# Modulation chunks scaled by ScalarE and summed by GpSimd, at new places in the weight queue and among TensorE's products

**Profiler page.** One profiled execution on the slowest core, in us unless ns is written; L12 is line 12 of the kernel. 1 busy time (PEld: TensorE's weight loads), 2 busy tenths in 40 slices (PEclk: granted clock), 3 DMA queues, 4 the chain that ended last, 5 costly groups with the idle time before them and its releaser, 6 DMA issues.

```text
span 1236.4 us, 18138 instructions
## 1 busy us (share of the span) xinstructions
PE 1151.8 (93%) x7409; PEld 884.5 (72%) x7409; DVE 612.0 (49%) x873; ACT 466.6 (38%) x769; POOL 338.7 (27%) x212
## 2 busy tenths in 40 slices
PE   8996699997969999695999999999999999999996
PEld 8985687897958878584888888656666566666664
DVE  6985547677584478248956565322222222222323
ACT  6651034632333363254355643323222222232322
POOL 1359960089830076949600000000000000000000
PEclk9998899998979999797999999999999999999999
DMA  9833331455644556455454656999999999999994
GB/s 329 278 137 136 137 111 34 144 198 201 218 163 174 197 165 243 136 203 184 159 204 151 251 211 255 417 426 424 422 421 424 422 422 425 423 422 424 423 422 205
DMA packets 82698, 332.01 MB, mean 269 GB/s; under 512 B 4555, under 2 KB 6926, under 8 KB 66110
## 3 DMA queue, kind: packets, MB, share of 16 engines
q1 hardware_dynamic: 81236, 328.43, 68.5%
q0 software_dynamic: 1088, 2.34, 0.9%
q10 hardware_dynamic: 298, 0.11, 0.0%
HBM read 329.83 MB, written 1.05 MB: 268 GB/s over the span
## 4 chain that ended last, share of the span: by engine, by line
PE 69%; POOL 13%; DVE 7%; DMA 6%; issue 2%; ACT 1%; SPq 1%; DVEq 0%; POOLq 0%; ACTq 0%
PE bank L1080 16%; PE bank L436 9%; PE bank L437 9%; PE bank L438 9%; PE bank L1099 8%; POOL ring L2592 8%; POOL ring L2596 5%; PE bank L1070 4%; DMA ring<-in_w_exp_down 3%; DMA ring<-in_w_ada 2%; DVE ring_r L1795 2%; DVE arena L1875 1%; DMA ring<-in_w_in 1%; PE bank L1127 1%; PE bank L1128 1%
## 5 line engine op out<-in xcount | busy, mean ns | idle before, releaser
L1795 DVE TENSOR_TENSOR ring_r<-ring,arena_r 128x2048 fp32r<-128x2048 f32 x93 | 222.8, 2404 | 166.5 <-ACT arena_r L1300 165.2
L1300 ACT ACTIVATE arena_r<-ring 128x2048 fp32r<-128x2048 f32 x93 | 177.3, 1916 | 225.1 <-PE bank L438 117.6
L2592 POOL TENSOR_SCALAR ring<-ring,small 128x512 f32<-128x512 f32 x96 | 181.4, 1907 | 219.2 <-DMA ring<-in_w_ada 194.1
L438 PE MATMUL bank<-arena_r,actT_r 128*128 128x512 f32 x384 | 150.7, 393 | 0.0
L436 PE MATMUL bank<-arena_r,tok_r 128*128 128x512 f32 x352 | 141.7, 403 | 2.4 <-DVE ring_r L1795 1.7
L2596 POOL TENSOR_TENSOR ring<-ring 128x512 f32<-128x512 f32 x84 | 141.1, 1703 | 2.9
L437 PE MATMUL bank<-ring_r,tok_r 128*128 128x512 f32 x352 | 138.4, 393 | 0.0
L2416 DVE TENSOR_TENSOR arena<-bank,arena 64x512 f32<-64x512 f32 x62 | 42.7, 688 | 175.3 <-PE bank L1099 174.6
L436 PE MATMUL bank<-tok_r,arena_r 128*128 128x256 f32 x352 | 100.5, 285 | 1.8 <-DVE actT_r L1812 1.2
L438 PE MATMUL bank<-tok_r,ring_r 128*128 128x256 f32 x352 | 99.2, 282 | 0.0
L437 PE MATMUL bank<-actT_r,arena_r 128*128 128x256 f32 x352 | 99.2, 282 | 0.0
(11 more groups left out here) (422 smaller groups left out, 1893.2 us busy)
## 6 DMA issues: line engine op xcount, KB each, us to landing
ring<-in_w_in SPq DMA_DIRECT2D x22, 2048.0 KB, 8.6
ring<-in_w_exp_down SPq DMA_DIRECT2D x22, 2048.0 KB, 21.3
ring<-in_w_exp_gate SPq DMA_DIRECT2D x21, 2048.0 KB, 22.0
arena<-in_w_exp_up SPq DMA_DIRECT2D x21, 2048.0 KB, 23.6
ring<-in_w_ff SPq DMA_DIRECT2D x16, 2048.0 KB, 8.6
ring<-in_w_ada SPq DMA_DIRECT2D x12, 2048.0 KB, 8.0
arena<-in_w_exp_gate SPq DMA_DIRECT2D x11, 2048.0 KB, 21.6
arena<-in_w_exp_down SPq DMA_DIRECT2D x10, 2048.0 KB, 21.2
```

The lines of the kernel that those rows point to most:

```text
L438: return mm(o, l[1], r[0], start=False, stop=stop)
L1300: A(hi, w, ACT.Copy).then_inc(S["w_high"], 1)
L1795: TT(half(i, ringR)[0], w, hi.bitcast(fp32), ALU.subtract).then_inc(S["w_rest"], 1)
L2592: i = nc.gpsimd.tensor_scalar(w[:, k, :], w[:, k, :], cs[:, k:k + 1], None, ALU.mult)
```

**Timings so far.**

- median of 3 runs: 1238.4 us (1237.07 to 1241.25)
- profiled execution: 1238.16 us, span 1236.4 us
- busy TensorE, VectorE, ScalarE, GpSimd: 1151.8, 612.0, 466.6, 338.7 us
- mean granted TensorE clock: 0.965 of full speed
- chain that ended last, by engine: TensorE 69%, GpSimd 13%, VectorE 7%, DMA 6%

**Computes.**

```python
x = first_block(x, ...)          # u @ w_in, attention + gated delta rule, @ w_out, relu(z)^2 FFN
# second block
mod = (jnp.dot(jax.nn.silu(c), w_ada[l]) + b_ada[l])[:, None, :]
sh1, sc1, g1, sh2, sc2, g2 = jnp.split(mod, 6, axis=-1)
h = rmsnorm(x, norm_mix[l]) * (1.0 + sc1) + sh1
proj = jnp.dot(h, w_in[l])       # retention and differential attention follow
...
x = x + g1 * jnp.dot(merged, w_out[l])
h2 = rmsnorm(x, norm_ffn[l]) * (1.0 + sc2) + sh2
x = x + g2 * hierarchical_moe(h2, ...)   # 32 experts
return rmsnorm(x, norm_final)
```

**Modification.** Ten of the twelve modulation chunks are scaled by ScalarE (`ada_scaled`), at places written into its stream; chunks 0 and 4 stay with GpSimd, which adds for all twelve. Each chunk's load and TensorE's `ada(c)` get new places: chunk 4 goes from the first FFN product into the first block's attention stage, 7 to 9 from the second block into the second FFN product. The parts of the second output chunk (`F0 + 2`, `F0 + 3`) are split earlier. `turns` replaces the sum of bank uses, since three `ada` calls name their bank.

```diff
-        ADA_FF1 = {3: 4, 6: 5, 7: 6}
-        ADA_STEP = {1: 7, 3: 8, 5: 9, 7: 10, 9: 11}
+        ADA_BY_POOL = (0, 4)
+        ADA_FF1 = {2: 5, 5: 6}
+        ADA_FF2 = {0: 7, 3: 8, 6: 9}
+        ADA_STEP = {3: 10, 5: 11}
+        ADA_Z = {1: 5, 6: 6, 12: 7}
+        ADA_HALF = {("ff2", 3, 0): 8, ("ff2", 6, 0): 9}
+        ADA_TURN = {0: 10, 3: 11}
...
-        ADA_BEHIND = {("win", 2): (0,), ("win", 6): (1, 2, 3), ("ff1", 3): (4,), ("ff1", 5): (5,), ("ff1", 7): (6,),
-                      ("win2", 1): (7,), ("win2", 3): (8,), ("win2", 5): (9,), ("win2", 7): (10,), ("win2", 9): (11,)}
+        ADA_BEHIND = {("win", 2): (0,), ("win", 6): (1, 2, 3, 4), ("ff1", 2): (5,), ("ff1", 5): (6,), ("ff2", 0): (7,),
+                      ("ff2", 3): (8,), ("ff2", 6): (9,), ("win2", 2): (10,), ("win2", 4): (11,)}
...
-            def ada(c):
-                pe.wait_ge(S["pool_step"], POOL_BIAS + 4 * (c + 1))
+            def ada(c, b=None):
+                pe.wait_ge(S["pool_step"], 1 + 3 * (c + 1) + sum(x <= c for x in ADA_BY_POOL))
...
-            ada(0)
...
                 if l == 0:
                     split_product("win", 6, "dg")
                 elif l == 1:
+                    ada(0)
+                elif l == 2:
                     ada(1)
-                elif l == 2:
                     att_turn()
                 elif l == 3:
-                    ada(2)
                     att_scores((0, 1))
                 else:
+                    ada(2)
                     att_scores((2, 3))
...
+            ada(4)
...
+                if c in ADA_FF2:
+                    ada(ADA_FF2[c], turns[0] % 8)
...
+            def ada_scaled(c):
+                n = place[("ada", c)]
+                act.wait_ge(S["c_silu"], 1)
+                act.wait_ge(w_in[n % NR], 16 * (n // NR + 1))
+                w = weights("ada", c)
+                for k in range(KT):
+                    i = A(w[:, k, :], w[:, k, :], ACT.Copy, scale=cs[:, k:k + 1])
+                i.then_inc(S["c_silu"], 1)
...
+            ada_scaled(1)
             act.wait_ge(S["a_ss"], 4)
...
+            ada_scaled(2)
             for t in range(T):
                 bk = wait_full(act, f"aT0{t}")
                 done(A(v3(aqkT[0], 4)[:, :, t * P:(t + 1) * P], v3(bk[:, :], 4), ACT.Copy, scale=qg8), f"aT0{t}")
+            ada_scaled(3)
...
                 done(A(zr[:, (c % 2) * 512:(c % 2 + 1) * 512], bk[:, :], ACT.Relu), f"z{c}")
+                if c in ADA_Z:
+                    ada_scaled(ADA_Z[c])
...
                 w_high(i)
+                if halves[i] in ADA_HALF:
+                    ada_scaled(ADA_HALF[halves[i]])
...
+                if s in ADA_TURN:
+                    ada_scaled(ADA_TURN[s])
...
             def ada(c):
                 n = place[("ada", c)]
-                pool.wait_ge(w_in[n % NR], 16 * (n // NR + 1))
                 w = weights("ada", c)
-                for k in range(KT):
-                    i = nc.gpsimd.tensor_scalar(w[:, k, :], w[:, k, :], cs[:, k:k + 1], None, ALU.mult)
-                chain(pool, i, "pool_step")
+                if c in ADA_BY_POOL:
+                    pool.wait_ge(w_in[n % NR], 16 * (n // NR + 1))
+                    for k in range(KT):
+                        i = nc.gpsimd.tensor_scalar(w[:, k, :], w[:, k, :], cs[:, k:k + 1], None, ALU.mult)
+                    chain(pool, i, "pool_step")
+                else:
+                    scaled[0] += 1
+                    pool.wait_ge(S["c_silu"], scaled[0])
```

More of the change, by code:

```diff
@@ L167, in program @@
         states = [KBE[:, 0:512], AT[:, 0:512]]
-        POOL_BIAS = 1
         dsq = [KB, KBE]
@@ L359, in program @@
         last_job = {}
-        uses, where, base = [0] * 8, {}, [0] * 8
+        uses, where, base, turns = [0] * 8, {}, [0] * 8, [0]
         def job(name):
-            return job_at(name, sum(uses) % 8)
+            turns[0] += 1
+            return job_at(name, (turns[0] - 1) % 8)
         def job_at(name, b):
@@ L424, in wait_actT @@
                     wait_read(pe, f"{name}{j}")
-            def ada(c):
-                pe.wait_ge(S["pool_step"], POOL_BIAS + 4 * (c + 1))
+            def ada(c, b=None):
+                pe.wait_ge(S["pool_step"], 1 + 3 * (c + 1) + sum(x <= c for x in ADA_BY_POOL))
                 w = weights("ada", c)
-                bk = begin(f"mod{c}")
+                bk = begin(f"mod{c}") if b is None else begin_at(f"mod{c}", b)
                 for j in range(4):
@@ L1466, in _ @@
             o_scale(0)
+            w_high(F0 + 2)
             o_copy(2)
+            w_high(F0 + 3)
             o_high(0)
@@ L1470, in _ @@
             o_scale(1)
-            w_high(F0 + 2)
-            w_high(F0 + 3)
             o_high(1)
@@ L1971, in _ @@
                         TT(q, q, bc(a_rs[:, xt * AH:(xt + 1) * AH], AD), ALU.mult).then_inc(S["a_qn"], 1)
-                    mod_cols(0)
                     for t in range(T):
@@ L1979, in _ @@
                     tt(v3(KBE, 8), v3(KB, 8), bc(edec, P), ALU.mult)
+                    mod_cols(0)
+                elif l == 2:
                     mod_cols(1)
-                elif l == 2:
                     for t in range(T):
@@ L1986, in _ @@
                 elif l == 3:
-                    mod_cols(2)
                     largest_score(range(4))
                 elif l == 4:
+                    mod_cols(2)
                     largest_score(range(4, 8))
@@ L2083, in _ @@
             o_rest(0)
+            w_rest(F0 + 2)
             o_squares(1)
             o_tokens(1)
+            w_rest(F0 + 3)
+            o_rest(1)
+            mod_cols(4)
             for c in range(4):
@@ L2088, in _ @@
             step(STT(sc1, modc[:, 8:16], 1.0, col("nmix", 0, 8), ALU.add, ALU.mult))
-            w_rest(F0 + 2)
-            w_rest(F0 + 3)
-            o_rest(1)
             def add_x(n, c, t):
@@ L2146, in _ @@
                 w_rest(i)
+                x = i - NH - F1 - 16
+                if x % 2 and x // 2 in ADA_FF2:
+                    mod_cols(ADA_FF2[x // 2])
             def add_ff(j):
@@ L2583, in _ @@
             nc.gpsimd.memset(bias[0:C, :, 256:256 + C], NEG).then_inc(S["bias_masked"], 1)
-            steps["pool_step"] = POOL_BIAS
+            steps["pool_step"] = 1
+            scaled = [1]
             def ada(c):
                 n = place[("ada", c)]
-                pool.wait_ge(w_in[n % NR], 16 * (n // NR + 1))
                 w = weights("ada", c)
-                for k in range(KT):
-                    i = nc.gpsimd.tensor_scalar(w[:, k, :], w[:, k, :], cs[:, k:k + 1], None, ALU.mult)
-                chain(pool, i, "pool_step")
+                if c in ADA_BY_POOL:
[6 more added lines that the diff above has]
+                    pool.wait_ge(S["c_silu"], scaled[0])
                 for n in (4, 2, 1):
@@ L2600, in _ @@
             pool.wait_ge(S["dscaled"], 4)
-            for c in range(4):
+            for c in range(5):
                 ada(c)
@@ L2608, in _ @@
             pool.dma_start(rowsB[:, 0:16], g["const"][:, o + P:o + P + 16]).then_inc(S["fold_in"], 16)
-            for c in range(4, 12):
+            for c in range(5, 12):
                 ada(c)
```

**After the run.** The edit saved 5.5% of the run time.

The changed kernel took 1171.6 us (median of 4 runs, 1167.08 to 1172.47), against 1239.2 us for the kernel before (median of 4). The ratio is 0.945, 95% interval 0.942 to 0.948. The profiled execution has a span of 1169.4 us, 67.0 us less than before.

A forecast was written before the change was run, and what follows sets the result against it. The prediction took TensorE to bound the kernel up to about 700 us, standing for GpSimd where the change acts. Its sum was 1238 - 55 - 18 - 2 = 1163 us, 8 times in 10 between 1140 and 1190.

The forecast's parts named there:

- The main mechanism: GpSimd's path per modulation chunk: change takes 15.3 us from it, so a chunk is ready some 17 us after load, not 27.
- the waits: TensorE's modulation products standing for GpSimd's last addition: 55 of the 65.1 us expected to go.
- the clock: TensorE's granted clock, 0.83 to 0.91 in the windows with these waits: 18 us of 25 us counted as coming back.
- the third: Earlier parts of the second output chunk: 2 us gained at most.
- room on ScalarE: ScalarE, busy 25 to 40% of the windows with these waits, can take eight copies a chunk, 4 to 5 us.
- some 17 us from the load: Modulation chunks: each ready some 17 us after its load, not 27.
- some wait stay at the first chunks or near chunk 11: TensorE's modulation products: what stays of the 65.1 us after 55 us go is some wait there.
- the way to a slower kernel: ScalarE, in order, stands for a chunk's load ahead of splits TensorE needs; near 1255 us; chance of slower 0.03.
- The expert stage moved forward whole: Expert stage behind the dense part: a stream of loads starting when slots are freed, so it moves forward whole.

**Why the prediction came out as it did.**

The time of 1171.6 us lies in the forecast range of 1140 to 1190 us and 8.6 us above the forecast 1163 us. The main mechanism was right, but the sum lacked waits that the change brought with it: of the three terms of the sum the waits gave 5.2 us less than forecast, the clock 1.3 us less, and the third nothing.

**The main cause: a shorter path from a chunk's load to its sum took away TensorE's waits for GpSimd.** Before, seven modulation products stood 65.1 us for GpSimd's last addition; after, none stands for it. That it is the shorter path, and not the new places by themselves, two runs show: with the new places but GpSimd scaling all chunks, 45.0 us of these waits stayed and the kernel took 1227.4 us; with the old places but ScalarE scaling ten chunks, 24.2 us stayed and it took 1198.1 us, beside 1236.1 us for the kernel before. Of these 24.2 us, 17.5 us are at the two chunks that GpSimd still scales; at the other ten, 47.1 us fell to 6.7. So the places alone are worth 9 us, the scaling by ScalarE alone 38 us, and both together 65 to 68 us.

Of the 45.0 us that the places alone leave, 28.5 us fall on chunks 5 to 9, which share one ring slot at the new places: with GpSimd scaling, the loop of load, scaling, adding and product takes 42 to 45 us for a chunk, more than the products that TensorE has between two such places; with ScalarE scaling, the chunks come every 35 to 37 us, at the pace of TensorE's own products. The other 16.5 us fall on chunks 1 and 3, which GpSimd works off behind others, 21 to 23 us each. With the path short the places gain more: from the scaling alone to both together TensorE's waits fall by 13.5 us net of the new ones, and its busy time by 12.5 us.

**Cost of ScalarE's scaling.** The prediction estimated 4 to 5 us for a chunk and room on ScalarE. The eight scalings of a chunk took 5.0 us, 0.71 us each with overlap, and ScalarE is busy 44% of the span. From the start of its scaling to its sum a chunk from 5 on took 17 to 20 us, where the prediction had some 17 us from the load.

**The step that missed: that 55 us of the 65.1 us of waiting would be gained.** The prediction let some wait stay at the first chunks or near chunk 11, for GpSimd. There it was too cautious: none of TensorE's products stood for GpSimd any more. But it left out of the sum that a modulation chunk also holds its ring slot until its product, and that ScalarE, in order, stands for the weights that are loaded there next. Of this came a new wait of 10.7 us at chunk 10. It belongs to the place and not to the scaling: at the new places with GpSimd scaling all chunks it was 10.2 us. The prediction had named a standing of ScalarE, but for a modulation chunk's own load, and only as the way to a slower kernel. With chunk 10's product moved one step ahead the wait fell to 2.0 us and the kernel took 1159.5 us. A second new wait, 4.2 us for VectorE's rest of a weight, follows in the chain on the load of chunk 7 and its scaling, then on 22.6 us of VectorE's work without a gap, and on a sine and a split by ScalarE, which stood 11.1 us for that work; it wasn't tried by itself, so its cause stays open.

All of TensorE's waits between 60 and 760 us went from 69.5 to 19.7 us, 49.8 us less and not 55. That the two are so near is in part luck: 10 us of waiting for GpSimd that the prediction kept did not stay, and 14.9 us of new waits that it lacked came in.

**The clock was a real term and nearly the size foreseen.** Before, TensorE's granted clock was 0.83 to 0.91 on average in the windows that held most of its waits for GpSimd, a mixture of its two levels, 1.2 and 2.4 GHz, and rose to 1.00 where the waits went. TensorE's busy time, with the same 7,409 matmuls, fell from 1151.8 to 1135.1 us: 16.7 us, where 18 were forecast. The Trainium skill, "TensorE: Matmul & The Clock Gate", Part 1, says that the throttled state is the default and activity releases it. The trace agrees: after the change the only windows between 60 and 700 us below 1.00 (0.93 and 0.90) are those that hold the two new waits, and with chunk 10's product one step ahead they were at 0.97 and 1.00. So a wait of TensorE costs more than its length: with that edit the two new waits fell by 8.7 and 1.8 us, and TensorE's busy time by another 2.3 us, together 12.8 of the 13.8 us by which the span fell.

**The earlier parts of the second output chunk were worth nothing.** The prediction gave them 2 us at most. With ScalarE's two parts and the first of VectorE's two put back, and nothing else, the kernel took 1170.4 us, no slower.

**The expert stage moved forward whole,** as foreseen: from the router's first product to the end it took 469.8 us before and after.

The sum that came out: 49.8 us of waits and 16.7 us of busy time are 66.5 of the 67.0 us by which the span fell, beside 75 us forecast.

**What to carry to other kernels.**

Work of a side engine whose result TensorE takes in program order is priced by the whole way from the free buffer to the result, load included, against the products that lie between two such results: here a loop of 42 to 45 us a chunk kept TensorE waiting and one of 35 to 37 us did not, and the new places alone gained 9 us while the loop was the longer one. When such a wait goes, look at what else the buffer holds up: here the next load into the slot, and behind it the in-order engine that splits it, became the next wait. And count the clock with each wait that goes: here 16.7 us of busy time came back beside 49.8 us of waiting.

**What the runs showed of the hardware that was not expected.**

The same addition on GpSimd took between 1.26 and 3.36 us (median 1.31) in the changed kernel. Seven of them took 8.9 us for chunk 3 (from 130.9 us), where VectorE worked mostly on PSUM operands, and 12 to 15 us for each of chunks 5 to 11, beside VectorE's weight splits (L1821, both inputs in SBUF), which took 2.3 to 3.4 us. Sixteen of the 84 additions took over 3 us; each of them began while a split was running and ended 1.1 to 1.2 us after the end of that split. The Trainium skill, "SBUF — State Buffer", section "SBUF: two separate sides", calls the port pair that VectorE and GpSimd share "an exclusive lock, not a bandwidth split". The timing of these sixteen agrees, but no run here took VectorE's splits away, so that cause is argued and not shown. ScalarE's 80 scalings, in the same stretches, all took between 0.70 and 0.73 us.
